# Rotated key and query rows split on GpSimd, the query doubled by ScalarE, and the keys' stage reordered

## What was changed

On GpSimd, `stack` replaces the one addition that wrote three equal copies of the rotated rows: it adds once into a plain tile, adds twice into the two high copies (rounded to fp32r), and writes the difference into the third place. After the transposition ScalarE copies all 96 rows, and VectorE's two low steps are gone; the query's scale is put into its factors instead. ScalarE doubles the query from PSUM with two activations, where VectorE copied in SBUF. Tiles 5 and 6 of the keys are normalized by VectorE from PSUM, so ScalarE's copies of them and GpSimd's two norms are gone. The lists of all four engines are in another order, and the weight `w_k` and the first block of x change places in memory. Not shown: the semaphores' names (one, `k_rope_ready` or `q_rope_ready`, takes the place of a high and a low one), and the casts that go with the new type of `krs` and `qrs`.

```diff
@@ -225,7 +225,7 @@
-NORM_ON_POOL = (5, 6)
+NORM_ON_POOL = ()
 A0, B0, R0, QN0, QR0 = 0, 9, 18, 27, 35
...
@@ -307,10 +307,11 @@
         vv = vv[:, :].rearrange("p (t h c) -> p t h c", t=NT + 1, h=HEADS)
         w_kv = [pair(f"w_kv{i}", [P, KT // 2, KVZ], raw=True) for i in range(2)]
         assert cursor[0] - region2 >= 4 * V_EARLY * HEADS * V_COLS
+        w_k = pair("w_k", [P, 2, HEADS * NOPE], raw=True)
+        assert cursor[0] - region2 >= 4 * (V_EARLY + 2) * HEADS * V_COLS
         place = cursor[0]
         x0 = take("x0", [P, 2, KT, OWN], F32R)
         x_parts[0] = (x0[:, 0], x0[:, 1], at("x0_raw", [P, KT, OWN], place + size([P, KT, OWN])))
-        w_k = pair("w_k", [P, 2, HEADS * NOPE], raw=True)
         assert cursor[0] <= region2_end
         cursor[0] = region2_end
         late = [region2 + SLOT * i for i in range(len(HI_LATE) + len(RAW_LAST))]
...
@@ -727,9 +726,16 @@
                                     fac[:, R0:R0 + NT + 1, None].to_broadcast([P, NT + 1, ROPE]), ALU.mult))
             link(rotate(krn[:, :, :], cos2[:, :, :], sin2[:, :, :], kra, krb, NT + 1))
-            pool.tensor_tensor(krs[:, :, :].rearrange("p t (a c) -> p t a c", a=3),
-                               kra[:, :, None, :].to_broadcast([P, NT + 1, 3, ROPE]),
-                               krb[:, :, None, :].to_broadcast([P, NT + 1, 3, ROPE]), ALU.add).then_inc(kr_ready, 1)
+
+            def stack(out, a, b, whole, n, high, low):
+
+                out = out[:, :, :].rearrange("p t (a c) -> p t a c", a=3)
+                pool.tensor_tensor(whole, a[:, :, :], b[:, :, :], ALU.add)
+                link(pool.tensor_tensor(out[:, :, high, :], a[:, :, None, :].to_broadcast([P, n, 2, ROPE]),
+                                        b[:, :, None, :].to_broadcast([P, n, 2, ROPE]), ALU.add))
+                return pool.tensor_tensor(out[:, :, low, :], whole, out[:, :, 0, :].bitcast(F32), ALU.subtract)
+
+            stack(krs, kra, krb, krn[:, :, :], NT + 1, slice(0, 3, 2), 1).then_inc(kr_ready, 1)
             def key_norm(t):
...
@@ -761,9 +767,7 @@
                                         fac[:, QR0:QR0 + HEADS, None].to_broadcast([P, HEADS, ROPE]), ALU.mult))
                 link(rotate(qraw[:, :, NOPE:HD], q_cos[:, None, :].to_broadcast([P, HEADS, ROPE]),
                             q_sin[:, None, :].to_broadcast([P, HEADS, ROPE]), qra, qrb, HEADS))
-                pool.tensor_tensor(qrs[:, :, :].rearrange("p h (a c) -> p h a c", a=3),
-                                   qra[:, :, None, :].to_broadcast([P, HEADS, 3, ROPE]),
-                                   qrb[:, :, None, :].to_broadcast([P, HEADS, 3, ROPE]), ALU.add).then_inc(qs_ready, 1)
+                stack(qrs, qra, qrb, qraw[:, :, NOPE:HD], HEADS, slice(0, 2), 2).then_inc(qs_ready, 1)
             def windows(step):
...
@@ -798,19 +802,17 @@
                 pool.memset(vv[:, NT, :, :].bitcast(F32), 0.0).then_inc(v_padded, 1)
             gain_weights(0)
-            query_heads()
             gain_weights(1)
             gain_weights(2)
             gain_weights(3)
+            query_heads()
+            split_lo(T_POOL + 1)
             query_rope()
-            split_lo(T_POOL + 1)
-            split_lo(T_MIX)
-            key_norm(5)
-            key_norm(6)
             windows(0)
             windows(1)
             pad_late_values()
             windows(2)
+            split_lo(T_MIX)
             windows(3)
             for n in IN_HALVES:
                 split_lo(n)
...
@@ -1026,18 +1028,25 @@
                     a.activation(q_a[rows, odd::2, :], ps[rows, Q_BANK, :].rearrange("p (h c) -> p h c", h=PAIRS),
                                  ACT.Copy, scale=q_scale[rows, :]).then_inc(qT_hi_ready, 1)
+            def double_q():
+
+                for odd in range(2):
+                    rows, other = slice(NOPE * odd, NOPE * (odd + 1)), slice(NOPE - NOPE * odd, P - NOPE * odd)
+                    a.activation(q_a[other, odd::2, :], ps[rows, Q_BANK, :].rearrange("p (h c) -> p h c", h=PAIRS),
+                                 ACT.Copy, scale=q_scale[rows, :]).then_inc(q_doubled, 1)
+
             def q_rope_high(half):
                 h = slice(4 * half, 4 * half + 4)
                 a.wait_ge(qrT_done, half + 1)
                 a.activation(q_r[0:3 * ROPE, h, :],
-                             ps[0:3 * ROPE, q_rope_bank(half), :].rearrange("p (h c) -> p h c", h=4), ACT.Copy, scale=SCALE).then_inc(qr_hi_ready, 1)
+                             ps[0:3 * ROPE, q_rope_bank(half), :].rearrange("p (h c) -> p h c", h=4), ACT.Copy).then_inc(q_rope_ready, 1)
             def key_rope_high(i):
                 group = KR_GROUPS[i]
                 c = slice(P * group[0], P * group[-1] + rows_of(group[-1]))
                 a.wait_ge(krT_done, i + 1)
                 a.activation(kr_stack[0:3 * ROPE, c], ps[0:3 * ROPE, key_rope_bank(i), 0:c.stop - c.start], ACT.Copy)\
-                    .then_inc(kr_hi_ready, 1)
+                    .then_inc(k_rope_ready, 1)
             def pooled_high():
                 a.wait_ge(p_ready, POOL_GROUPS)
...
@@ -1045,54 +1054,53 @@
             key_squares(0)
             pool_high(0)
+            key_root(0)
             pool_high(1)
             key_squares(1)
-            key_root(0)
             pool_high(2)
+            values(0)
+            pool_high(3)
             key_root(1)
-            pool_high(3)
+            values(1)
             query_roots()
-            values(0)
-            values(1)
             key_squares(2)
+            key_root(2)
+            values(2)
+            key_squares(3)
+            kT_high(0)
             key_rope_high(0)
-            key_root(2)
-            key_squares(3)
-            key_rope_high(1)
-            values(2)
-            key_rope_high(2)
-            kT_high(0)
-            kT_high(1)
-            split_hi(T_POOL + 1)
             key_root(3)
             key_squares(4)
+            key_rope_high(1)
+            split_hi(T_POOL + 1)
+            key_root(4)
+            qT_high()
+            kT_high(1)
+            key_squares(5)
+            key_rope_high(2)
+            double_q()
             kT_high(2)
-            qT_high()
-            key_root(4)
-            key_copy(5)
+            key_squares(6)
+            values(3)
             kT_high(3)
-            key_squares(5)
-            values(3)
-            kT_high(4)
-            key_copy(6)
-            key_squares(6)
-            split_hi(T_MIX)
             key_root(5)
             key_root(6)
+            kT_high(4)
             key_squares(7)
+            kT_high(5)
             key_root(7)
+            split_hi(T_MIX)
             key_squares(8)
-            kT_high(5)
             kT_high(6)
             key_root(8)
+            values(4)
             kT_high(7)
-            values(4)
             values(5)
             q_rope_high(0)
             values(6)
-            q_rope_high(1)
             kT_high(8)
             values(7)
+            q_rope_high(1)
             pooled_high()
             a.activation(r2[:, :], ss[:, 0:1], ACT.Exp, scale=0.0)
...
@@ -1415,33 +1423,12 @@
                 rows = slice(NOPE * odd, NOPE * (odd + 1))
                 d.wait_ge(qT_hi_ready, odd + 1)
+                d.wait_ge(q_doubled, 2)
                 d.wait_ge(q_zeros_ready, 1)
                 d.scalar_tensor_tensor(out=q_b[rows, odd::2, :],
                                        in0=ps[rows, Q_BANK, :].rearrange("p (h c) -> p h c", h=PAIRS),
                                        scalar=q_scale[rows, :], in1=q_a[rows, odd::2, :].bitcast(F32),
                                        op0=ALU.mult, op1=ALU.subtract).then_inc(qT_lo_ready, 1)
-
-            def double_q(odd):
-
-                rows, other = slice(NOPE * odd, NOPE * (odd + 1)), slice(NOPE - NOPE * odd, P - NOPE * odd)
-                d.tensor_copy(q_a[other, odd::2, :], q_a[rows, odd::2, :].bitcast(F32)).then_inc(q_doubled, 1)
-
-            def q_rope_low(half):
-
-                h, rows = slice(4 * half, 4 * half + 4), slice(2 * ROPE, 3 * ROPE)
-                d.wait_ge(qr_hi_ready, half + 1)
-                d.scalar_tensor_tensor(out=q_r[rows, h, :],
-                                       in0=ps[rows, q_rope_bank(half), :].rearrange("p (h c) -> p h c", h=4),
-                                       scalar=SCALE, in1=q_r[rows, h, :].bitcast(F32),
-                                       op0=ALU.mult, op1=ALU.subtract).then_inc(qr_lo_ready, 1)
-
-            def key_rope_low(i):
-
-                group, rows = KR_GROUPS[i], slice(ROPE, 2 * ROPE)
-                c = slice(P * group[0], P * group[-1] + rows_of(group[-1]))
-                d.wait_ge(kr_hi_ready, i + 1)
-                d.tensor_tensor(kr_stack[rows, c], ps[rows, key_rope_bank(i), 0:c.stop - c.start],
-                                kr_stack[rows, c].bitcast(F32), ALU.subtract).then_inc(kr_lo_ready, 1)
             def fold_input(step):
...
@@ -1478,68 +1465,64 @@
             key_sums(0)
```

(121 more changed lines are left out.)

## The computation

```python
z = rms_norm(h, attn_norm_g) @ w_in                 # pooling, query, key/value latent, rotary key
u_pool, c_q, c_kv, k_rope = split(z)
y_pool = multiscale_pool(u_pool, w_pool, pool_scale)
q = (rms_norm(c_q, g_q) @ w_q_b)                    # 8 heads x (64 plain + 32 rotary)
k_nope, v = split(rms_norm(c_kv, g_kv) @ w_kv_b)    # 8 heads x (64 + 64)
q_nope, q_rope, k_nope, k_rope = (rms_norm(a, g) for a in ...)
q_rope, k_rope = apply_rope(q_rope), apply_rope(k_rope)
s = (q_nope @ k_nope.T + q_rope @ k_rope.T) * 96 ** -0.5
o = softmax(causal(s)) @ v
h = h + concat(y_pool, o) @ w_out
h = h + (silu(g @ w_gate) * (g @ w_up)) @ w_down    # g = rms_norm(h), inner width 2816
```

## Baseline

| | before |
|---|---|
| median of 3 runs | 248.27 us (248.21 to 248.75) |
| time of the profiled execution | 248.51 us |
| span of its slowest core (the 8 cores: 243.9 to 246.7) | 246.7 us |
| TensorE (PE) busy | 230.6 us, 93% |
| VectorE (DVE) busy | 198.0 us, 80% |
| ScalarE (ACT) busy | 173.2 us, 70% |
| GpSimd (POOL) busy | 62.5 us, 25% |
| keys' stage on the slowest core | about 52 to 103 us |

### Its profile

The page is one execution under the profiler, slowest core; times in us unless marked ns, Lnnn a source line. Parts: engine busy times, 40 slices in busy tenths (PEclk is TensorE's granted clock), DMA queues, the critical chain, the costliest instruction groups (busy, mean ns, idle before and its releaser), DMA issues.

```text
span 246.7 us, 3611 instructions; the slowest of 8 cores (243.9 to 246.7 us)
## 1 busy us (share of the span) xinstructions
PE 230.6 (93%) x1286; PEld 198.1 (80%) x1286; DVE 198.0 (80%) x318; ACT 173.2 (70%) x248; POOL 62.5 (25%) x69
## 2 busy tenths in 40 slices
PE   6499999999967989799999989999999999999994
PEld 6499999887846977589998767788888888888983
DVE  1559995788998998788997539998978969969782
ACT  2668887869888265589896289979929749469340
POOL 3000060039990675107657461000000000000000
PEclk9869999999976999999999999999999999999998
DMA  5999999671046000798320299999999999999302
GB/s 108 318 311 353 287 349 310 240 281 63 0 139 244 4 0 0 238 282 331 88 89 0 82 307 299 332 335 340 356 336 343 343 348 340 340 347 360 137 0 85
DMA packets 10001, 55.90 MB, mean 227 GB/s; under 512 B 1376, under 2 KB 1632, under 8 KB 4608
## 3 DMA queue, kind: packets, MB, share of 16 engines
q1 hardware_dynamic: 9952, 55.67, 67.6%
q0 software_dynamic: 32, 0.00, 0.0%
HBM read 55.15 MB, written 0.52 MB: 226 GB/s over the span
## 4 chain that ended last, share of the span: by engine, by line
PE 69%; DVE 14%; DMA 5%; ACT 4%; issue 4%; POOL 2%; SPq 0%; DVEq 0%; ACTq 0%
PE ps L1674 19%; PE ps L1675 18%; PE ps L1676 18%; DVE kn L1410 4%; PE ps L2021 3%; PE ps L2008 3%; DMA w_raw<-in_w 3%; DMA w_kv_raw<-in_w_kv 3%; PE ps L1964 1%; PE ps L1965 1%; PE ps L1961 1%; DVE vv L1398 1%; POOL win L777 1%; DVE ss_k L1371 1%; ACT w_hi L861 1%
## 5 line engine op out<-in xcount | busy, mean ns | idle before, releaser
L1222 DVE TENSOR_TENSOR w_lo<-w_raw,w_hi 128x2048 fp32r<-128x2048 f32 x32 | 71.8, 2289 | 6.3 <-ACT w_hi L848 6.3
L848 ACT ACTIVATE w_hi<-w_raw 128x2048 fp32r<-128x2048 f32 (+2 forms) x44 | 72.5, 1695 | 0.1
L792 POOL TENSOR_TENSOR w_lo<-w_raw,w_hi 128x1024 fp32r<-128x1024 f32 (+1 forms) x15 | 30.1, 2022 | 31.9 <-ACT w_hi L848 31.9
L1674 PE MATMUL ps<-w_hi,gT_hi 128*128 128x512 f32 (+1 forms) x96 | 36.6, 381 | 0.2 <-DVE w_lo L1222 0.2
L1676 PE MATMUL ps<-w_hi,gT_lo 128*128 128x512 f32 (+1 forms) x96 | 35.9, 374 | 0.0
L1675 PE MATMUL ps<-w_lo,gT_hi 128*128 128x512 f32 (+1 forms) x96 | 35.9, 374 | 0.0
L1674 PEld LDWEIGHTS ps<-w_hi,gT_hi 128*128 128x128 f32 x96 | 18.1, 188 | 3.8 <-DVE w_lo L1222 0.6
L1676 PEld LDWEIGHTS ps<-w_hi,gT_lo 128*128 128x128 f32 x96 | 18.0, 188 | 3.4
L1675 PEld LDWEIGHTS ps<-w_lo,gT_hi 128*128 128x128 f32 x96 | 18.1, 188 | 3.2
L1674 PE MATMUL ps<-w_kv_hi,x_hi 128*128 128x288 f32 (+1 forms) x64 | 19.1, 298 | 0.0
L1182 ACT ACTIVATE actT_hi<-ps 128x512 fp32r<-128x512 f32 (+1 forms) x6 | 3.4, 563 | 22.2 <-PE ps L2118 22.2
(11 more groups left out here) (231 smaller groups left out, 568.7 us busy)
## 6 DMA issues: line engine op xcount, KB each, us to landing
w_raw<-in_w SPq DMA_DIRECT2D x39, 1024.0 KB, 14.1
x_rows<-in_x_rows SPq DMA_DIRECT2D x7, 512.0 KB, 7.8
w_raw<-in_w SPq DMA_DIRECT2D x3, 768.0 KB, 16.5
x_raw<-in_x SPq DMA_DIRECT2D x2, 1024.0 KB, 13.8
w_kv_raw<-in_w_kv SPq DMA_DIRECT2D x2, 576.0 KB, 7.7
x_raw<-in_x SPq DMA_DIRECT2D x1, 1104.0 KB, 20.7
x_raw<-in_x SPq DMA_DIRECT2D x1, 576.0 KB, 7.4
x_raw<-in_x SPq DMA_DIRECT2D x1, 512.0 KB, 10.9
```

The source lines that it names most:

```text
L792: pool.tensor_tensor(w_lo[s][:, c], w_raw[s][:, c], w_hi[hi_slot(n)][:, c].bitcast(F32), ALU.subtract).then_inc(w_lo_on_pool, 1)
L848: last = a.activation(w_hi[hi_slot(n)][:, c], w_raw[s][:, c], ACT.Copy, scale=gain)
L1222: last = d.tensor_tensor(w_lo[s][:, 0:w], w_raw[s][:, 0:w], w_h[:, 0:w].bitcast(F32), ALU.subtract)
L1674: pe.matmul(out, l_h, r_h, start=first, stop=False)
```

## Timing with the edit

The kernel now needs 1.6% less time.

| | before | after |
|---|---|---|
| median, 4 runs each | 248.48 us (248.21 to 248.75) | 244.47 us (244.27 to 244.89) |
| span of the slowest core | 246.7 us | 243.1 us |
| cores' spans | 243.9 to 246.7 us | 240.5 to 243.1 us |

The changed kernel is faster by 4.0 us: the ratio is 0.9843, with a 95% interval from 0.9821 to 0.9865. That is three times the 1.3 us forecast, and outside the range.

The account below looks back on a forecast made before the run. VectorE was taken to bound the keys', queries' and values' stage; 3.8 us removed and 1.5 us added leave 2.2 us less, about 60% of it counted as 1.3 us: 248.3 to 247.0 us, range 245.4 to 249.0 us.

Parts of the forecast that it names:

- What bounds the stage: Keys, queries and values stage, about 58 to 103 us: VectorE bounds it, busy 8.88 and 9.32 us of two 10 us windows.
- What VectorE is relieved of: Keys' stage: VectorE loses about 3.8 us of subtractions and copies, gains 1.5 us of norms and scaling, net 2.2 us less.
- the small scaling of the factors: Keys' stage: a small added operation on VectorE, put at about 0.15 us within the 1.5 us it gains.
- What GpSimd pays: Splits of rotated rows: about 2.8 us for keys instead of 2.07 us, the same for queries' rows, mostly hidden.
- The share that reaches the end: Whole kernel: handovers and in-order queues let about 60% of the 2.2 us become time, 1.3 us.
- The clock: Keys' stage: TensorE's granted clock is 0.66 in one window; a new order may save more if that stop shrinks, unpriced.
- The way to the other side: Keys' stage: waits for the normed query and ScalarE's doubling stall VectorE over 3 us, giving 249.3 us; chance of slower 0.21.

## Review

### Why the forecast had the direction right and the size wrong

**What bounds the stage: right for work that is added, not for work that is taken away.** The forecast took VectorE as the bound of the keys' stage. In the changed kernel's order, work put back on VectorE costs about its length. With the low parts of all rotated rows made on VectorE again, it was busy 3.7 us longer, and on the one core that kept its full clock at the stage's end the stage took 49.8 us instead of 46.1 us, 3.7 us more. With the keys' part alone back, 2.5 us of busy time made the kernel 2.8 us slower (247.3 us against 244.5 us), and with the query's doubling back 1.5 us of it made the stage 1.1 us longer at full clock (47.2 us). But with two norms moved from VectorE to GpSimd it was busy 1.3 us less, and the kernel took 244.8 us, no less: VectorE stood 1.6 us longer, with new waits of 1.2 us for a root of ScalarE and 0.7 us for GpSimd.

**What VectorE is relieved of: right, in part by luck.** The forecast said 2.2 us net. In the stage VectorE is busy 44.10 us before and 41.78 us after, 2.3 us less. One term was wrong and hid behind another: the small scaling of the factors was put at 0.15 us and took 0.87 us, while GpSimd was multiplying weights in SBUF (the on-chip memory), and the weights' subtractions got 0.7 us cheaper (3.3 us against 4.0 us), which no term foresaw.

**What GpSimd pays: right.** Estimated at 2.8 us each for the keys' and the queries' rows, it took 3.06 us (0.81, 1.44 and 0.81) and 2.74 us (0.73, 1.28 and 0.73). It was hidden: on the slowest core no wait of TensorE or VectorE in the stage is put down to GpSimd.

**The share that reaches the end: wrong, and this is the main miss.** The forecast counted 60% of the relief, on the general ground that in-order queues lose some, which gave 1.3 us, and it put the new order of the lists at nothing. The kernel won 4.0 us. No such share belongs to the relief. With the splits on GpSimd and the doubling on ScalarE, but the lists in the old order, VectorE was busy 4.0 us less than before and the kernel took 248.8 us: nothing came through. The same work in the new order took 244.8 us. The term that failed is the 60%, and with it the order that had no price; it was worth 4.0 us. By the books of the slowest core, the stage went from 49.90 to 46.11 us: 2.3 us less of VectorE's busy time, 0.6 us of standing that went even where the clock had been full (4.96 to 4.33 us), and 0.84 us of standing that the slowest core had on top of that (5.80 us against 4.96 us).

**The clock: named, and not priced.** That last 0.84 us goes with TensorE's clock. Before, TensorE stopped for 2.05 us ahead of keys' tile 5 on the slowest core, fell to 1.2 GHz 0.85 us later and stayed there until about 78.3 us, through a second stop of 1.37 us for the norm of tile 4; the granted clock between 70 and 80 us was 0.66, and VectorE then waited 0.89 us for squares. After, it was 1.00 on all cores of the profiled execution, and the longest stops there were 1.04 and 0.99 us. Why it stayed up is not shown: before, four of the eight cores made the same stops as the others and kept 2.4 GHz. The forecast mentioned the dip as a possible bonus. Since the metric is the slowest of eight cores, and four of them had the dip, it was part of the time.

**The way to the other side: it did not occur here, but it was real.** The forecast feared that ScalarE's doubling would stand ahead of other work and stall VectorE by over 3 us. In the changed kernel the wait ahead of the query's low part is 0.19 us. In the old order it did happen in part: with the splits and the doubling there, VectorE waited 1.9 us for a root behind the doubling and 2.1 us for squares on the slowest core, and the kernel took 248.8 us, no gain. With the doubling left on VectorE in that order the stage took 48.0 us at full clock, against 48.8 and 49.2 us with it on ScalarE.

**The main cause of the outcome** is thus the pair, and neither half. With the norms of tiles 5 and 6 on GpSimd throughout, the kernel before took 248.6 us, the splits and the doubling in the old order 248.8 us, the old operations in the new order 252.5 us, and the splits and the doubling in the new order 244.8 us. In the old order the relief of VectorE turns into standing: on the slowest cores from 44.1 us busy it went to 40.1 us, and from 5.8 us standing to 10.3 us. For the same work the new order cut VectorE's standing from 8.5 to 5.9 us on cores at full clock (stage 49.2 and 46.4 us), and there no core lost its clock in this stage, where six of eight had in the old order. The move of the two norms to VectorE is worth nothing in the new order (244.5 us with it, 244.8 us without), and cost 5.2 us in the old one (254.0 us), where TensorE then waits for VectorE's norm before it may overwrite the PSUM bank (PSUM holds the matmuls' results).

What stays open: no run put the steps that were given back at other places of the new lists, so a part of the 252.5 us, and of the 5.6 us that all rotary low parts on VectorE cost, may belong to those places. Which of the many moves in the lists saves the waits was not tried one by one, and no run held the stops of TensorE while changing nothing else. The splits without the doubling in the old order, and the doubling back on VectorE in the new one, were read from the stage on four cores of another chip.

### What to carry to other kernels

A list of steps per engine and the engines' loads belong together: a load moved without its order, or an order without its loads, can cost more than the pair gains, so judge the pair, and don't discount a saving on the bounding engine by a general share: here the same saving gave nothing in one order and, with the order, 4.0 us in the other. Compare busy and standing time of that engine between two marks of the stage, on a core at full clock and on the slowest one. Moving a reader of PSUM to a later, busier engine moves the moment at which the bank is free, and so the next matmul.

### What was not expected of the hardware

Some of VectorE's operations on SBUF depended on what GpSimd did at that moment. The same subtraction of 512 columns of weights took 0.74 us when GpSimd was idle and 1.71 us while GpSimd was splitting weights (kernel before, slowest core; VectorE's rows, then GpSimd's):

```profile
64.57 0.74 DVE L1208 SCALAR_TENSOR_TENSOR w_lo<-w_raw,cols,w_hi 128x512 fp32r<-128x512 f32 x1
...
72.79 1.71 DVE L1208 SCALAR_TENSOR_TENSOR w_lo<-w_raw,cols,w_hi 128x512 fp32r<-128x512 f32 x1
...
77.28 0.74 DVE L1208 SCALAR_TENSOR_TENSOR w_lo<-w_raw,cols,w_hi 128x512 fp32r<-128x512 f32 x1
```

```profile
64.79 1.12 POOL L720 TENSOR_TENSOR qra<-qraw,q_cos 128x256 f32<-128x256 f32 x1
...
68.98 4.97 POOL L792 TENSOR_TENSOR w_lo<-w_raw,w_hi 128x512 fp32r<-128x512 f32 x4 [0.31 <-ACT w_hi L848]
80.38 1.29 POOL L792 TENSOR_TENSOR w_lo<-w_raw,w_hi 128x512 fp32r<-128x512 f32 x1 [6.42 <-ACT w_hi L848]
```

Not every meeting costs VectorE: at 64.57 us it kept its 0.74 us, and GpSimd's multiplication took 1.12 us, where it takes 0.74 us in the changed kernel. A copy of 64x512 in SBUF took 0.42 us beside an idle GpSimd in the kernel before and 0.75 to 0.78 us with GpSimd busy. The scaling of 8 columns took 0.87 us; one of 9 columns beside an idle GpSimd took 0.17 us. Reciprocals of 8 columns (0.20 us) and sums of squares (0.68 us) kept their time, and so did operations that read PSUM (norms 688 to 692 ns, values' low parts 745 to 749 ns in the kernels compared). The Trainium skill ("GPSIMD Engine Reference", Key points) says that GpSimd shares its SBUF interfaces with VectorE and contends with VectorE's instructions that take two SBUF inputs or a two-port mode. The trace agrees for the subtraction, which has two SBUF inputs.

Also not expected: the same stop of TensorE did not bring the same clock everywhere. With all rotary low parts on VectorE, TensorE stopped for 2.78 to 2.81 us near the stage's end on all eight cores. On seven it ran at 1.2 GHz for a part of the last values and the first scores (granted clock 0.57 to 0.83 from 101 to 105 us), and the stage took 51.6 to 51.8 us; on the eighth it kept 2.4 GHz, and the stage took 49.8 us. The seven paid for the stop a second time, with 2 us.
